# Gate row in two parts between ranking rounds, expert tokens in halves, last megabyte and output rows in column halves, identity transposes in TensorE's pauses

## What was changed

The gate row's eight matmuls are split into four behind the first ranking round and four behind the third, each followed by transposes of the identity into a bank that nobody reads. More such transposes follow the first expert's pick and its turn, and three units of the last expert. The places go to another bank. Gain and shift of an expert's tokens are applied in two halves, and the first two units wait for one half each. The last megabyte of weights is loaded in two column halves, and its matmuls wait for each. The residual's banks are ordered by token block, so that one square takes a block's 1024 columns; the output is stored in four pieces instead of two.

```diff
-                sp.dma_start(mslot(g, 1), w[e, j, :, 2048:4096]).then_inc(S["last_unit_landed"], 16)
+                for c in range(2):
+                    sp.dma_start(mslot(g, 1)[:, c * D:c * D + D], w[e, j, :, 2048 + c * D:2048 + c * D + D]).then_inc(S[f"last_half{c}_landed"], 16)
...
             for t in range(TT):
-                sp.wait_ge(S["out_ready"], t + 1)
-                sp.dma_start(out[0, t * P:t * P + P, :], outw[:, t, :]).then_inc(S["out_stored"], 16)
-            sp.wait_ge(S["out_stored"], 16 * TT)
+                for n in range(2):
+                    sp.wait_ge(S["out_ready"], 2 * t + n + 1)
+                    sp.dma_start(out[0, t * P:t * P + P, n * 512:n * 512 + 512], outw[:, t, n * 512:n * 512 + 512]).then_inc(S["out_stored"], 16)
+            sp.wait_ge(S["out_stored"], 32 * TT)
...
             for n in range(4):
-                if n == 3:
-                    act.wait_ge(S["gate_rows"], 1)
-                    A(g2b[:, :], X[:, 2, :], ACT.Copy).then_inc(S["gate_row_ready"], 1)
                 act.wait_ge(S["nat_done"], n + 1)
-                A(x2[:, n % 2, (n // 2) * 512:(n // 2) * 512 + 512], XB[n], ACT.Copy, scale=rr[:, n % 2:n % 2 + 1]).then_inc(S["lin_emptied_by_act"], 1)
+                A(x2[:, n // 2, (n % 2) * 512:(n % 2) * 512 + 512], XB[n], ACT.Copy, scale=rr[:, n // 2:n // 2 + 1]).then_inc(S["lin_emptied_by_act"], 1)
+            act.wait_ge(S["gate_rows"], 1)
+            A(g2b[:, :], X[:, 2, :], ACT.Copy).then_inc(S["gate_row_ready"], 1)
...
             for t in range(TT):
-                for n in range(2):
-                    act.wait_ge(S["scatter_done"], 4 * NE - 3 + 2 * t + n)
-                    A(outw[:, t, n * 512:n * 512 + 512], XB[2 * n + t], ACT.Square,
-                      accum_out=fs[:, 2 * t + n:2 * t + n + 1]).then_inc(S["final_sq"], 1)
+                act.wait_ge(S["scatter_done"], 4 * NE - 2 + 2 * t)
+                b0 = pos["xnat"][2 * t] % 4
+                A(outw[:, t, :].rearrange("p (n d) -> p n d", n=2), L[:, b0:b0 + 2, :], ACT.Square,
+                  accum_out=fs[:, t:t + 1]).then_inc(S["final_sq"], 1)
...
-                link(V.match_replace(wk, m8, left, -1.0))
+                done(V.match_replace(wk, m8, left, -1.0), "ranked")
+                dve.wait_ge(S["ranked"], r + 1)
...
-            places = X[:, 2, 0:TT * NE].rearrange("p (t e) -> p t e", t=TT)
+            places = X[:, 1, 0:TT * NE].rearrange("p (t e) -> p t e", t=TT)
...
             def expert_tokens(e):
 
                 dve.wait_ge(S["tokens_turned"], e + 1)
-                V.tensor_tensor(xe[:, :, :, :], TURNB.rearrange("p (x q c) -> p x q c", x=2, q=4), gain_of, ALU.mult).then_inc(S["expert_scaled"], 1)
-                dve.wait_ge(S["expert_scaled"], e + 1)
-                V.tensor_tensor(xe[:, :, :, :], xe[:, :, :, :], shift_of, ALU.add).then_inc(S["expert_tokens"], 1)
+                turned = TURNB.rearrange("p (x q c) -> p x q c", x=2, q=4)
+                for x in range(2):
+                    V.tensor_tensor(xe[:, x, :, :], turned[:, x, :, :], gain_of[:, x, :, :], ALU.mult).then_inc(S["expert_scaled"], 1)
+                    dve.wait_ge(S["expert_scaled"], 2 * e + x + 1)
+                    V.tensor_tensor(xe[:, x, :, :], xe[:, x, :, :], shift_of[:, x, :, :], ALU.add).then_inc(S["expert_tokens"], 1)
...
-                dve.wait_ge(S["final_sq"], 2 * t + 2)
-                link(V.tensor_tensor(fs[:, 2 * t:2 * t + 1], fs[:, 2 * t:2 * t + 1], fs[:, 2 * t + 1:2 * t + 2], ALU.add))
-                link(V.tensor_scalar(fs[:, 2 * t:2 * t + 1], fs[:, 2 * t:2 * t + 1], 1.0 / D, EPS, ALU.mult, ALU.add))
-                done(V.reciprocal(fr[:, t:t + 1], fs[:, 2 * t:2 * t + 1]), f"final_inv{t}")
+                dve.wait_ge(S["final_sq"], t + 1)
+                link(V.tensor_scalar(fs[:, t:t + 1], fs[:, t:t + 1], 1.0 / D, EPS, ALU.mult, ALU.add))
+                done(V.reciprocal(fr[:, t:t + 1], fs[:, t:t + 1]), f"final_inv{t}")
...
                 for n in range(2):
-                    last = V.scalar_tensor_tensor(outw[:, t, n * 512:n * 512 + 512], XB[2 * n + t], fr[:, t:t + 1], fgb[:, n * 512:n * 512 + 512],
-                                                  ALU.mult, ALU.mult)
-                done(last, "out_ready")
+                    done(V.scalar_tensor_tensor(outw[:, t, n * 512:n * 512 + 512], XB[2 * t + n], fr[:, t:t + 1], fgb[:, n * 512:n * 512 + 512],
+                                                ALU.mult, ALU.mult), "out_ready")
...
+            def keep_busy(bank, n):
+
+                for _ in range(n):
+                    nc.tensor.transpose(bank[:, 0:P], ident, ident)
...
-                out_of_bank(pe, "wout2", 2 * (n // 2) + 1)
+                out_of_bank(pe, "wout2", 2 * (n % 2) + 1)
                 for q in range(4):
-                    t, k = n % 2, 4 * (n // 2) + q
+                    t, k = n // 2, 4 * (n % 2) + q
                     last = MM(XB[n][:, q * P:q * P + P], hT[:, k, t * P:t * P + P], ident, start=(q == 0), stop=True, skip_group_check=True)
...
-            for k in range(KT):
-                h0 = HD * (k // 4)
-                last = MM(X[h0:h0 + HD, 2, (k % 4) * P:(k % 4) * P + P], ones[:, 0:HD], dg[:, k, :], start=True, stop=True)
+            for part in range(2):
+                pe.wait_ge(S["ranked"], 1 + 2 * part)
+                for k in range(4 * part, 4 * part + 4):
+                    h0 = HD * (k // 4)
+                    last = MM(X[h0:h0 + HD, 2, (k % 4) * P:(k % 4) * P + P], ones[:, 0:HD], dg[:, k, :], start=True, stop=True)
+                keep_busy(X[:, 0, :], (4, 7)[part])
             last.then_inc(S["gate_rows"], 1)
-            pe.wait_ge(S["gate_row_ready"], 1)
             reached(pe, "places")
             for t in range(TT):
-                last = nc.tensor.transpose(X[:, 2, t * NE:t * NE + NE], rs[0:NE, 2, t * P:t * P + P], ident[0:NE, 0:NE])
+                last = nc.tensor.transpose(X[:, 1, t * NE:t * NE + NE], rs[0:NE, 2, t * P:t * P + P], ident[0:NE, 0:NE])
             last.then_inc(S["routing"], 1)
...
                 last.then_inc(S["picked"], 1)
+                if e == 0:
+                    keep_busy(X[:, 0, :], 2)
                 pe.wait_ge(S["expert_rows"], e + 1)
                 for x in range(2):
                     last = nc.tensor.transpose(TURNB[:, x * P:x * P + P], xrow.rearrange("p (m x) -> p x m", x=2)[:, x, :], ident)
                 last.then_inc(S["tokens_turned"], 1)
+                if e == 0:
+                    keep_busy(X[:, 0, :], 3)
...
-                pe.wait_ge(S["expert_tokens"], e + 1)
                 for u in range(16):
+                    if u < 2:
+                        pe.wait_ge(S["expert_tokens"], 2 * e + u + 1)
...
-                    elif g == LASTG:
-                        pe.wait_ge(S["last_unit_landed"], 16)
                     j, x = (u - 16) // 2, (u - 16) % 2
                     for c in range(2):
+                        if g == LASTG and x == 1:
+                            pe.wait_ge(S[f"last_half{c}_landed"], 16)
                         for nb in range(2):
                             b = 2 * nb + c
                             last = MM(X[CAP * b:CAP * b + CAP, 2, :], hTe[:, 2 * x + c, CAP * j:CAP * j + CAP],
                                       mslot(g, u)[:, c * D + nb * 512:c * D + nb * 512 + 512], start=(u == 16), stop=(u == EU - 1))
                     last.then_inc(S["expert_unit_done"], 1)
+                    if e == NE - 1:
+                        keep_busy(X[:, 0, :], {19: 13, 21: 2, 23: 4}.get(u, 0))
...
-                        MM(XB[2 * n + t], ge[h0:h0 + HD, t, :], ys[h0:h0 + HD, :], start=False, stop=True, skip_group_check=True
+                        MM(XB[2 * t + n], ge[h0:h0 + HD, t, :], ys[h0:h0 + HD, :], start=False, stop=True, skip_group_check=True
                            ).then_inc(S["scatter_done"], 1)
...
                 if e == 0:
                     reached(pe, "places_kept")
+                    pe.wait_ge(S["gate_row_ready"], 1)
```

## The computation

```python
def ec_moe(h, router_w, w1, w3, w2):                 # h (1, 256, 1024), 16 experts, width 2048
    cap = CAPACITY_FACTOR * N // N_EXPERTS            # 32 tokens
    aff = softmax(h @ router_w)                       # (b, n, e)
    gates, idx = lax.top_k(jnp.swapaxes(aff, 1, 2), cap)
    xg = h[idx]                                       # (b, e, cap, 1024)
    a = jnp.einsum('becd,edf->becf', xg, w1)
    b = jnp.einsum('becd,edf->becf', xg, w3)
    y = jnp.einsum('becf,efd->becd', jax.nn.silu(a) * b, w2)
    return scatter_add(idx, y * gates[..., None])

def second_block(...):
    ...
    h2 = modulate_2(rmsnorm(x, norm2_g[l]), sh2, sc2)
    x = x + g2 * ec_moe(h2, router_w[l], exp_w1[l], exp_w3[l], exp_w2[l])
    return rmsnorm(x, final_g)
```

## Where the time went without the edit

| | |
|---|---|
| median of 3 runs | 1656.61 us (1655.23 to 1658.82) |
| profiled execution: own time, span | 1659.5 us, 1657.4 us |
| busy: PE, PEld, DVE, ACT | 77%, 42%, 24%, 13% of the span |
| DMA: bytes, mean rate | 545.05 MB, 329 GB/s |
| chain that ended last: PE, DMA, DVE | 46%, 45%, 5% |
| last weights landed, span's end | 1645.5 us, 1657.4 us |

### Its profile

One profiled execution on the slowest core, in us unless ns is written; L12 is line 12 of the kernel. 1 busy time (PEld: TensorE's weight loads), 2 busy tenths in 40 slices (PEclk: granted clock), 3 DMA queues, 4 the chain that ended last, 5 costly groups with the idle time before them and its releaser, 6 DMA issues.

```text
span 1657.4 us, 16562 instructions
## 1 busy us (share of the span) xinstructions
PE 1273.0 (77%) x7160; PEld 701.8 (42%) x7160; DVE 392.6 (24%) x796; ACT 219.2 (13%) x427; POOL 50.7 (3%) x75
## 2 busy tenths in 40 slices
PE   5999999999999998988556666655566666656655
PEld 2776578888888877862111111111111111111111
DVE  4577653454032546530000000000000000000001
ACT  2323422122202241110000000000000000000001
POOL 1100000000000012000000000000000000000000
PEclk9999999999999999999877877888877887887788
DMA  9887959666544543568999999999999999999996
GB/s 354 206 195 288 328 188 325 217 230 216 190 150 149 164 129 132 230 242 373 428 428 427 428 428 428 427 428 429 428 427 427 428 429 428 427 427 428 427 428 293
DMA packets 109977, 545.05 MB, mean 329 GB/s; under 512 B 5907, under 2 KB 73268, under 8 KB 78996
## 3 DMA queue, kind: packets, MB, share of 16 engines
q1 hardware_dynamic: 104860, 524.83, 80.3%
q0 software_dynamic: 3040, 16.34, 2.6%
q10 hardware_dynamic: 2008, 2.85, 0.5%
HBM read 539.79 MB, written 4.19 MB: 328 GB/s over the span
## 4 chain that ended last, share of the span: by engine, by line
PE 46%; DMA 45%; DVE 5%; ACT 1%; another core or an unknown queue 1%; issue 1%; SPq 0%; DVEq 0%
DMA arena<-in_exp_w_dram 25%; DMA ring<-in_exp_w_dram 18%; PE L L1585 12%; PE L L1812 6%; PE L L1781 4%; PE X L2046 3%; PE X L2018 3%; PE X L1753 3%; PE L L1929 2%; PE L L1719 2%; DMA ring<-in_w_ada_dram 2%; PE L L2057 2%; PE L L1596 1%; PE L L1531 1%
## 5 line engine op out<-in xcount | busy, mean ns | idle before, releaser
L2018 PE MATMUL X<-arena,HR 128*32 128x512 f32 x1104 | 164.4, 726 | 108.9 <-DMA arena<-in_exp_w_dram 98.9
L1585 PE MATMUL L<-tok,ring 128*128 128x256 f32 x960 | 212.5, 383 | 2.0 <-ACT tok L604 1.6
L1585 PEld LDWEIGHTS L<-tok,ring 128*128 128x128 f32 x960 | 183.3, 192 | 34.6 <-issue 9.8
L2018 PE MATMUL X<-ring,HR 128*32 128x512 f32 x784 | 126.9, 779 | 76.7 <-DMA ring<-in_exp_w_dram 71.8
L2046 PE MATMUL X<-arena,HI 128*32 128x512 f32 x592 | 96.9, 785 | 55.8 <-DMA arena<-in_exp_w_dram 52.4
L1427 DVE TENSOR_TENSOR HR<-HR,X 128x512 f32<-128x512 f32 x16 | 11.0, 688 | 513.2 <-ACT HR L859 513.2
L2018 PEld LDWEIGHTS X<-arena,HR 128*32 128x32 f32 x1104 | 33.0, 121 | 227.7 <-DMA arena<-in_exp_w_dram 156.9
L1812 PE MATMUL L<-tok,ring 128*128 128x256 f32 x448 | 101.0, 384 | 0.0
L2018 PEld LDWEIGHTS X<-ring,HR 128*32 128x32 f32 x784 | 24.7, 127 | 171.3 <-DMA ring<-in_exp_w_dram 118.2
L1812 PEld LDWEIGHTS L<-tok,ring 128*128 128x128 f32 x448 | 85.6, 193 | 14.1 <-issue 2.8
L2046 PE MATMUL X<-ring,HI 128*32 128x512 f32 x320 | 56.6, 844 | 34.1 <-DMA ring<-in_exp_w_dram 31.3
(11 more groups left out here) (370 smaller groups left out, 1315.1 us busy)
## 6 DMA issues: line engine op xcount, KB each, us to landing
arena<-in_exp_w_dram SPq DMA_DIRECT2D x105, 2048.0 KB, 49.5
ring<-in_exp_w_dram SPq DMA_DIRECT2D x69, 2048.0 KB, 49.8
ring<-in_w_in_dram SPq DMA_DIRECT2D x34, 1024.0 KB, 5.5
tok<-in_exp_w_dram SPq DMA_DIRECT2D x17, 2048.0 KB, 50.1
ring<-in_w_ada_dram SPq DMA_DIRECT2D x24, 1024.0 KB, 8.8
ring<-in_w_up_dram SPq DMA_DIRECT2D x22, 1024.0 KB, 7.0
arena<-in_ada_w_dram POOLq DMA_DIRECT2D x13, 1024.0 KB, 6.3
ring<-in_ada_w_dram SPq DMA_DIRECT2D x11, 1024.0 KB, 5.0
```

Of the source, the lines that this page charges most:

```text
L1585: last = MM(L[:, j % 4, m * T:m * T + T], w[:, k, m * P:m * P + P], src(k), start=(k == 0), stop=(k == KT - 1))
L2018: last = MM(X[CAP * j:CAP * j + CAP, w, :], xe[:, k % 2, k // 2, :], mslot(g, u)[:, j * 512:j * 512 + 512], start=(k == 0), stop=(k == KT ...
```

## Forecast, written ahead of the run

The weight stream was taken to bound the kernel from the first expert on. Savings of 2.6 us at the head and about 1.4 at the end summed to 4.0 us, giving 1652.6 us, range 1650.3 to 1655.9.

## Measured

New time over old: 0.9975, so close to no change.

The changed kernel takes 1654.53 us (median of 20 runs, 1651.98 to 1655.52); the kernel before, in 20 runs beside them, 1657.97 us (1655.23 to 1660.53). The ratio is 0.9975, 95% interval 0.9969 to 0.9982: 3.44 us, or 0.2%, faster.

A forecast was written before the change was run, and what follows sets the result against it.

The forecast's parts named there:

- The stream waits for the first pair: First expert: the next weight transfer waits for the first pair's matmuls; bringing that pair forward moves stream and end by as much.
- The filled pauses hold the clock: Ranking to first expert: gate row in two parts and identity transposes fill TensorE's pauses, so the clock stays at 1.00.
- The sizes at the head: Ranking to first pair: first pair saves 1.7 us, pick 0.43, turn 0.2, tokens in halves about 0.3; together 2.6.
- Column halves leave half of the 1.11 us of matmuls behind the last landing, saving 0.55: Last megabyte of weights: loaded in column halves, only half of 1.11 us of matmuls stays behind the last landing, saving 0.55.
- The rest of the end: After the last matmuls: one square per token block and one sum fewer save about 0.4 us, half-size last store 0.5.
- The stream: Weight transfers from the first expert on: about 430 GB/s until the last megabyte, moved forward whole; no change in length forecast.

## Review

### Why the prediction was right, and where a step of it missed

The change gained 3.44 us, and some 2.3 of them come from TensorE's clock at one pair of matmuls, the first of the first expert, and just ahead of it. The fill of TensorE's pauses is the gate row's matmuls spread over the ranking rounds, with 16 transposes of the identity behind them, behind the first pick and behind the first turn. Put into the kernel before by itself, it shortened the way from the first ranking operation to that pair's release by 2.27 us, and the time fell to 0.9983 of before (0.9974 to 0.9991). In the kernel before TensorE paused during the ranking, the granted clock fell to half, 1.2 of 2.4 GHz, and the first expert's first pair held its buffer for 3.70 us; with the pauses filled it stays at 2.4 GHz and the pair takes 1.99. The weight stream, which sets the end of the rest of the kernel, waits for that pair. Where the forecast failed is one term at the end: loading the last megabyte in column halves was to save 0.55 us and saved 0.03.

- **The stream waits for the first pair: right.** With 46 more transposes (some 5 us) ahead of that pair the kernel took 4.1 us more than the changed one by the ratios (1.0000 and 0.9975 of the kernel before); with the same 46 behind the second pair the ratio was 0.9976, and its interval, 1.5 us either way, leaves no room for those 5 us.
- **The filled pauses hold the clock: right, and the identities are what holds it.** It was forecast that the clock stays at 1.00 up to the first pair. With those 16 transposes alone taken out of the changed kernel, the clock was 0.50 from ahead of the first pick until 749 us, and the first pair took 3.70 us again. With the fill alone put into the kernel before, the clock was 1.00 and the pair took 1.99. Each kernel has one trace; in all five with the fill the clock is 1.00 up to that pair, in all three without the transposes it is 0.50 when the pair begins. Of transposes the Trainium skill, "TensorE: Matmul & The Clock Gate", Part 4: PE-mode transpose, says that the full clock does not engage for them, as they do not count as TensorE work in the same way. These runs differ: 16 identity transposes are the whole difference between a clock of 0.50 and one of 1.00, and during 46 of them in a row the clock stayed at 1.00; the measurement decides. What the runs show is that transposes keep the higher level; whether transposes alone also raise the clock to it was not run.
- **The sizes at the head: right.** Forecast 1.7 for the first pair, 0.43 for the pick, 0.2 for the turn and 0.3 for the tokens in halves, 2.6 in all; measured 1.71, 0.36, 0.20 and 0.27, and 2.60 from the first ranking operation to the weight transfer (13.32 to 10.72). The pair's saving came out of two times that were both 0.5 to 0.6 us too low: 3.1 and 1.45 us were forecast, 3.70 and 1.99 measured up to the transfer. They were taken from the records in a stretch of 4 us, 20 and 44, and a record that lies across the edge of a stretch counts in both. In the timelines four records follow every 0.86 us at the lower clock and every 0.43 us at the higher, so 16 take 3.44 and 1.72 us, and some 0.26 us more pass up to the transfer. The error is nearly the same in both times, so the difference was right.
- **"Column halves leave half of the 1.11 us of matmuls behind the last landing, saving 0.55": wrong.** They left 1.08, and saved 0.03. The kernel sends each megabyte's matmuls to four groups of 32 columns of the array, a column half to two of the four, and the half takes as long as the whole: four records 1.05 us, eight 1.06. With the last megabyte in one transfer again and all else as in the changed kernel, the time from the start of the matmuls behind the last landing to the end was 10.78 us, beside 10.81 in halves. Of tiles in the array the Trainium skill, "TensorE: Matmul & The Clock Gate", Part 3: Packing small matmuls — row/col tiling, says that matmuls on different tiles run concurrently; the trace agrees, by these two times. The count of records was taken for the time.
- **The rest of the end: right in size.** From the end of the first scatter to the first scaling, the chain has 2.17 us before (1648.68 to 1650.85) and 1.84 now (1642.51 to 1644.35); the second block's sum, gone too, gives 0.20 more, so 0.53 where 0.4 was forecast. From the end of the last scaling to the end of the span it is 3.0 us before (1654.4 to 1657.4) and 2.5 now (1647.7 to 1650.2), 0.5 as forecast. Together the end gave 1.03 instead of 1.4: 11.84 us before and 10.81 now, and 11.90 with the fill alone, which has none of the changes at the end. No run takes the squares and the stores apart; their shares are read from the rows. The transposes in the last expert have no share that shows: without them, in the kernel before and in the one with the fill alone, the clock was 1.00 from 1639 us up to the last matmul and the eight records behind the last landing took 1.06 us.
- **The stream: not in the sum, open.** From the first released transfer to the matmuls behind the last landing it took 0.35 us longer than before. The two kernels, the one with the fill alone and the five other variants lie 0.9 us apart there (894.78 to 895.67). The lowest two are the kernel before and the one with the fill alone (894.99), which have neither the tokens in halves nor the changes in the last expert and at the end; no run tells why.

So 2.60 and 1.03 less 0.35 make 3.28 us in the traces, against 3.44 measured and 4.0 forecast. The forecast time, 1652.6, lies 1.9 us under the measured one, of which 1.4 is its starting point: 1656.61, the median of three runs, where 20 runs gave 1657.97. The ratio it came to, 0.9976, is inside the measured interval.

### What to carry to other kernels

Where a long stream of transfers waits for one short piece of TensorE work, look at the clock of just that piece, and fill the pauses ahead of it: 16 spare transposes, with eight matmuls spread between them, moved 900 us of transfers forward by about 2 us, while 5 us of extra work a pair later cost nothing that showed. Before halving a wait by splitting the work behind it, see whether the parts already run side by side. For a change of a few microseconds, set the two traces against each other from a common operation just ahead of the change, since the openings may differ by more than the change is worth.

### What the hardware showed that was not expected

**A shorter pause, yet an earlier fall.** In the changed kernel without the 16 transposes, its gate row still in two parts, TensorE worked for 1.06 and 1.09 us between pauses, and then stood still from 737.63 to 738.97; the clock fell within that pause of 1.3 us, some 5 us after the first ranking operation at 733.63. With the gate row in one piece again and no transposes either it stood still from 737.83 to 740.81, 3.0 us, and the clock was 1.00 through that pause and until 742, over 6 us after the first ranking operation at 735.46; it fell while TensorE worked again. So the last pause alone did not set the fall; why the second kernel kept the clock longer was not tried.

**The opening has the same step by itself.** In a stretch of the opening, which no kernel here changes, the kernel before has

```profile
38.00:42.00 4.00, 2.50 (x6) 2.09 (x7) 3.51 (x10) 3.15 (x8) 0.00 (x0) 0.50 1.06 386
```

and the changed kernel

```profile
38.00:42.00 4.00, 4.00 (x19) 3.53 (x20) 2.06 (x6) 2.63 (x7) 0.00 (x0) 1.00 1.05 386
```

The clock is 0.50 in the one and 1.00 in the other. The 32 matmul records that begin there (at 39.50 and 37.97 us) took 9.51 and 7.14 us. That makes 2.4 of the 3.9 us between the two profiles ahead of the ranking; whether it also makes the spread of 5.3 us among the 20 runs of the kernel before was not tried.
